# DeltaNet layer turned by half an iteration, with loaded tap diagonals, more state buffers and one more TensorE tap at the end of each ConvFFN

## The edit

Stage A is split into a projection and a convolution. Iteration `it` now convolves head `it` and then projects head `it + 1`; iteration 0 projects head 0 first. The 15 diagonals of a head are loaded from a tensor in HBM by GpSimd's queue, after the last convolution of the head before, where ScalarE built them. The last head has two more state buffers, laid over the diagonals, and there is a fourth buffer for the output gate (`g_Z`); `g_OS` is laid over `g_ON`. The last two of the 22 chunks of each ConvFFN take four taps on TensorE instead of three. Weights of a head are in the load order one iteration earlier.

```diff
-        return [("gdnG", l)] * (it == 0) + [("gdnA", l, it)] * (it < HEADS) + [("gdnD", l, 0)] * (it == 6)
+        return [("gdnG", l), ("gdnA", l, 0)] * (it == 0) + [("gdnA", l, it + 1)] * (it + 1 < HEADS) + [("gdnD", l, 0)] * (it == 6)
...
+def g_a_parts(it):
+
+    return [("proj", 0)] * (it == 0) + [("conv", it)] + [("proj", it + 1)] * (it + 1 < HEADS)
+
+
+def na_steps(it):
+    return sum(len(G_PROJ if part == "proj" else G_CONV) for part, _ in g_a_parts(it))
...
-        out.append((NA, A(l, it)))
+        out.append((na_steps(it), A(l, it)))
...
-        self.dcwT_d = di("dcwT", [128, 120])
+        self.dn_diag = di("dn_diag", [8, 128, 15 * 128])
...
+    def g_state(self, h, i):
+
+        slot = i // 2
+        return self.g_SFL[slot - 2] if h == HEADS - 1 and slot >= 2 else self.g_SFA[slot % 2]
...
-    return [(dr, 1) for dr in range(3)] + ([(1, 0)] if c < 8 else [])
+    return [(dr, 1) for dr in range(3)] + ([(1, 0)] if c < 8 or c >= NCH - 2 else [])
...
+    def g_A(l, it):
+        for part, h in g_a_parts(it):
+            yield from g_proj(l, h) if part == "proj" else g_conv(h)
...
-        for n, (j, tt) in enumerate(G_PROJ):
-            t0, t1 = TILES[tt]
-            for m in range(2 * n, min(2 * n + 2, 15)):
-                w = (m // 5) * 40 + h * 5 + m % 5
-                dg = act.activation(M.g_DG[:, m, :], M.ident, AF.Copy, scale=M.dcwT[:, w:w + 1])
-            if n == 7:
-                dg.then_inc(*S("g_dg").inc(h))
+        for j, tt in G_PROJ:
...
-            new, old = M.g_SFA[slot % 2], M.g_SFI if i == 0 else M.g_SFA[((i - 1) // 2) % 2]
+            new, old = M.g_state(h, i), M.g_SFI if i == 0 else M.g_state(h, i - 1)
             dve.wait_ge(*S("g_e_ps").at(h, i))
-            if i % 2 == 0 and (slot >= 2 or h > 0):
+            if i % 2 == 0 and slot >= 2 and h == HEADS - 1:
+                dve.wait_ge(*S("g_conv_ps").at(h, 2, 1))
+            elif i % 2 == 0 and (slot >= 2 or h > 0):
...
+    def gdnI(l, it):
+
+        for h in [0] * (it == 0) + [it + 1] * (it + 1 < HEADS):
+            pool.wait_ge(*(S("g_conv_ps").at(h - 1, 2, 1) if h else S("g_cpz").at()))
+            pool.dma_start(out=M.g_DG.rearrange("p m n -> p (m n)"), in_=M.dn_diag[h]).then_inc(*S("g_dg").inc(h, by=16))
```

More of the change, by code:

```diff
@@ L198, in last_reader @@
         return (ld[0][:-1] + "I", ld[1], 0)
-    if ld[0] in ("gdnA", "mlA"):
-        return (ld[0][:-1] + "I", ld[1], ld[2])
+    if ld[0] == "gdnA":
+        return ("gdnI", ld[1], max(ld[2] - 1, 0))
+    if ld[0] == "mlA":
+        return ("mlI", ld[1], ld[2])
     if ld[0] in ("gdnD", "mlD") and ld[2] == 0:
@@ L265 @@
 B_STEPS = _b_steps()
-NA, NB, NC, ND, NG = len(G_PROJ) + len(G_CONV), len(B_STEPS), 3 * NTI + 7, 16, 12
+NB, NC, ND, NG = len(B_STEPS), 3 * NTI + 7, 16, 12
 G_PRE = ("G", "V0", "M", "Q")
@@ L421, in __init__ @@
         self.ml_normT = sb("ml_normT_s", [128, 1])
-        self.dcwT = sb("dcwT_s", [128, 120])
         self.lmask = sb("lmask_s", [128, 7, 128], BF16)
@@ L511, in _gdn @@
         assert off >= 1536
+        o_dg = off
         self.g_DG, = many(1, [15, 128], BF16)
+        self.g_SFL = [cv(o_dg + 256 * i, [2, 128])[0] for i in range(2)]
         self.g_TH = many(2, [512])
@@ L519, in _gdn @@
         self.g_V = many(3, [8, 128], BF16)
-        self.g_Z = many(3, [NT], BF16)
+        self.g_Z = many(4, [NT], BF16)
         self.g_SEL, = many(1, [16, 128], BF16)
@@ L547, in _gdn @@
         self.g_Sb, self.g_RP, self.g_VN = many(3, [2, 128], BF16)
-        self.g_OS, = many(1, [512])
         self.g_SSB, = many(1, [8])
         self.g_SSQ, self.g_TQ, self.g_RI = many(3, [8])
+        o_on = off
         self.g_ON, = many(1, [8, 128], BF16)
+        self.g_OS = cv(o_on, [512])[0]
         self.g_OG = many(4, [NT], BF16)
@@ L904, in g_gates, with g_proj @@
         yield
-    def g_A(l, h):
+    def g_proj(l, h):
         slot, ready = slot_of(M, S, ("gdnA", l, h))
@@ L920, in g_A, with g_conv @@
             yield
+    def g_conv(h):
         pe.wait_ge(*S("g_dg").at(h))
@@ L1536, in g_C @@
                     act.wait_ge(*S("g_o_ps").at(h, i))
-                sf = two(M.g_SFA[(i // 2) % 2])
+                sf = two(M.g_state(h, i))
                 if i % 2 == 1:
@@ L1882, in g_A, with g_conv @@
                 dve.wait_ge(*S("g_zt").at(h, tt))
-                dve.scalar_tensor_tensor(M.g_Z[h % 3][:, t0:t1], M.g_TH[tt], 1.0, M.freed_by("g_z", h, tt)[:],
+                dve.scalar_tensor_tensor(M.g_Z[h % 4][:, t0:t1], M.g_TH[tt], 1.0, M.freed_by("g_z", h, tt)[:],
                                          ALU.add, ALU.mult).then_inc(*S("g_z").inc(h, tt))
             yield
+    def g_conv(h):
         for st in G_CONV:
@@ L2021, in g_C @@
         dve.wait_ge(*S("g_ot_ps").at(h))
-        dve.scalar_tensor_tensor(M.g_OG[h % 4], t[:].bitcast(BF16), M.g_nw[:, 0:1], M.g_Z[h % 3], ALU.mult,
+        dve.scalar_tensor_tensor(M.g_OG[h % 4], t[:].bitcast(BF16), M.g_nw[:, 0:1], M.g_Z[h % 4], ALU.mult,
                                  ALU.mult).then_inc(*S("g_og").inc(h))
@@ L2319, in fnet1 @@
         pool.dma_start(out=M.lmask[:].rearrange("p a b -> p (a b)"), in_=M.lmask_d).then_inc(*S("ld_pool").inc(by=16))
-    stages = dict(fnet1=fnet1)
+    def gdnI(l, it):
+        for h in [0] * (it == 0) + [it + 1] * (it + 1 < HEADS):
+            pool.wait_ge(*(S("g_conv_ps").at(h - 1, 2, 1) if h else S("g_cpz").at()))
+            pool.dma_start(out=M.g_DG.rearrange("p m n -> p (m n)"), in_=M.dn_diag[h]).then_inc(*S("g_dg").inc(h, by=16))
+    stages = dict(fnet1=fnet1, gdnI=gdnI)
     load_fnet(0)
@@ L2345, in gdnI @@
             sp.wait_ge(*S("g_sf").at(h, 2 * slot + 1))
-            sp.dma_start(out=M.nsd[slot, h], in_=M.g_SFA[slot % 2]).then_inc(*S("g_nsd%d" % (slot % 2)).inc(h, slot, by=16))
+            sp.dma_start(out=M.nsd[slot, h], in_=M.g_state(h, 2 * slot)).then_inc(*S("g_nsd%d" % (slot % 2)).inc(h, slot, by=16))
     def mlI(l, it):
@@ L2384, in sp_program @@
                                     (M.cbT, M.cbT_d), (M.mpar, M.mpar_d), (M.msel, M.msel_d), (M.ml_normT, M.ml_normT_d),
-                                    (M.dcwT, M.dcwT_d), (M.gpar, M.gpar_d), (M.keep, M.keep_d), (M.selcol, M.selcol_d))):
+                                    (M.gpar, M.gpar_d), (M.keep, M.keep_d), (M.selcol, M.selcol_d))):
         sp.dma_start(out=dst[:], in_=src).then_inc(*S("ld_sp").inc(i, by=16))
@@ L2501, in _prep @@
     shared["dn_wg"] = wg.reshape(1024, 192)
-    shared["dcwT"] = np.ascontiguousarray(np.moveaxis(_fm(f("dn_conv_w")[0]), 1, 2)).reshape(128, 120)
+    taps5 = _fm(f("dn_conv_w")[0])
+    dia = np.zeros((8, 128, 15, 128), np.float32)
+    row = np.arange(128)
+    for j in range(3):
+        for tap in range(5):
+            dia[:, row, j * 5 + tap, row] = taps5[:, tap, j * 8:j * 8 + 8].T
+    shared["dn_diag"] = dia.reshape(8, 128, 1920)
     gp = np.zeros((4, 32, 2), np.float32)
```

## The computation

```python
qkv, z, gates = jnp.split(h @ w_in, ...)
qkv = jax.nn.silu(dwconv_seq(qkv, conv_w))            # 5 taps over the sequence
q = l2norm(q) * (DN_DK ** -0.5); k = l2norm(k)
# gdn_chunked: chunks, both directions
a_mat = jnp.where(strict, (kb @ k.T) * decay, 0.0) + eye
u = triangular_solve(a_mat, v * beta); w = triangular_solve(a_mat, kb * exp(gc))
def step(s, xs):                                      # sequential over the chunks
    v_new = u_n - w_n @ s
    o_n = qd_n @ s + qk_n @ v_new
    s = s * exp(gl_n) + kd_n.T @ v_new
    return s, o_n
o = rmsnorm(o_f + o_b, norm_g) * jax.nn.silu(z)
y = o @ w_out
# ConvFFN: 3x3 depthwise convolution of the gate half on a 64-wide grid
g = dwconv_grid(g, conv_w) + conv_b;  y = (silu(g) * a) @ w_down
```

## The kernel as it stood

| | before |
|---|---|
| time, median of 3 runs (lowest to highest) | 2609.08 us (2607.29 to 2768.21) |
| the profiled execution's own time | 2605.99 us |
| its span on the core shown | 2604.4 us |
| TensorE (PE) busy | 2151.8 us, 83% |
| VectorE (DVE) busy | 1669.0 us, 64% |
| ScalarE (ACT) busy | 1172.7 us, 45% |
| GpSimd (POOL) busy | 119.2 us, 5% |
| share of the chain that ended last | PE 68%, DVE 12%, ACT 8%, issue 7%, DMA 4% |
| granted TensorE clock, by core | 0.904 to 0.913 |

### Profiler output for the unedited kernel

One profiled execution on the slowest core, in us unless ns is written; L12 is line 12 of the kernel. 1 busy time (PEld: TensorE's weight loads), 2 busy tenths in 40 slices (PEclk: granted clock), 3 DMA queues, 4 the chain that ended last, 5 costly groups with the idle time before them and its releaser, 6 DMA issues.

```text
span 2604.4 us, 41920 instructions; the slowest of 8 cores (2589.8 to 2604.4 us)
## 1 busy us (share of the span) xinstructions
PE 2151.8 (83%) x14072; PEld 1116.0 (43%) x14072; DVE 1669.0 (64%) x2463; ACT 1172.7 (45%) x2563; POOL 119.2 (5%) x185
## 2 busy tenths in 40 slices
PE   1999999777677777666899978779589997989997
PEld 0644443334444444344344434444334443834443
DVE  0227887556666666575788775545578876058886
ACT  2435332645555545453633253765663325254322
POOL 1010000000000000000000000000000000000000
PEclk9999999978888888876999996888799999999999
DMA  9996433233313331423533213534453335312321
GB/s 184 135 147 93 74 65 51 38 46 51 58 28 56 46 53 26 71 42 67 94 62 65 51 33 52 86 61 82 80 91 61 65 61 87 66 31 40 72 45 65
DMA packets 100700, 174.72 MB, mean 67 GB/s; under 512 B 7312, under 2 KB 80016, under 8 KB 93840
## 3 DMA queue, kind: packets, MB, share of 16 engines
q0 software_dynamic: 82288, 154.35, 36.7%
q1 hardware_dynamic: 18208, 17.68, 2.4%
HBM read 315.86 MB, written 10.50 MB: 125 GB/s over the span
## 4 chain that ended last, share of the span: by engine, by line
PE 68%; DVE 12%; ACT 8%; issue 7%; DMA 4%; DVEq 0%; POOL 0%; ACTq 0%; POOLq 0%; SPq 0%
PE ps L780 12%; PE ps L797 11%; PE ps L839 8%; PE ps L814 5%; PE ps L918 4%; PE ps L744 4%; PE ps L1202 4%; PE ps L856 3%; PE ps L764 2%; DVE scr L1967 2%; DMA scr<-w_ada 2%; PE ps L947 2%; PE ps L725 1%; PE ps L1000 1%; PE ps L1014 1%
## 5 line engine op out<-in xcount | busy, mean ns | idle before, releaser
L1789 DVE SCALAR_TENSOR_TENSOR scr<-scr,cwT_s 128x1024 f32<-128x1024 bf16 x408 | 523.8, 1284 | 34.9 <-DVE scr L1789 1.4
L1382 ACT ACTIVATE scr<-scr,cbT_s 128x1024 f32<-128x1024 f32 x88 | 101.2, 1150 | 391.3 <-DVE scr L1789 391.3
L1708 DVE SCALAR_TENSOR_TENSOR X<-ps,MOD,X 128x512 f32<-128x512 f32 x160 | 118.5, 748 | 184.2 <-PE ps L765 106.5
L1401 ACT CAST scr<-ps 128x512 bf16<-128x512 f32 x176 | 103.1, 588 | 238.9 <-PE ps L797 238.9
L797 PE MATMUL ps<-H,slot 128*128 128x512 bf16 x736 | 171.1, 386 | 13.0 <-ACT H L1343 13.0
L780 PE MATMUL ps<-H,slot 128*128 128x512 bf16 x736 | 171.5, 387 | 9.2 <-DVE scr L1775 9.2
L1359 ACT ACTIVATE scr<-X 128x512 bf16<-128x512 f32 x144 | 89.5, 627 | 172.3 <-DVE X L1708 128.1
L918 PE MATMUL ps<-H,slot 128*128 128x512 bf16 x512 | 150.2, 448 | 13.6 <-DMA slot<-dn_wh 6.1
L780 PE MATMUL ps<-H,scr 128*128 128x512 bf16 x672 | 154.8, 384 | 3.3 <-DVE scr L1775 3.3
L797 PE MATMUL ps<-H,scr 128*128 128x512 bf16 x672 | 153.7, 382 | 3.6 <-ACT H L1343 3.6
L814 PE MATMUL ps<-scr 128*128 128x512 bf16 x592 | 145.7, 384 | 6.3 <-ACT scr L1406 6.3
(11 more groups left out here) (321 smaller groups left out, 3687.4 us busy)
## 6 DMA issues: line engine op xcount, KB each, us to landing
slot<-w_ada POOLq DMA_DIRECT2D x38, 1024.0 KB, 11.7
slot<-w_up POOLq DMA_DIRECT2D x23, 1024.0 KB, 9.4
scr<-w_up POOLq DMA_DIRECT2D x21, 1024.0 KB, 12.6
scr<-w_down POOLq DMA_DIRECT2D x24, 448.0 KB, 6.9
scr<-w_ada POOLq DMA_DIRECT2D x10, 1024.0 KB, 21.4
slot<-dn_wh POOLq DMA_DIRECT2D x8, 1024.0 KB, 10.2
slot<-ml_wh POOLq DMA_DIRECT2D x8, 896.0 KB, 8.9
slot<-tab POOLq DMA_DIRECT2D x5, 1024.0 KB, 12.6
```

The costliest lines, as they stand in the source:

```text
L1708: return dve.scalar_tensor_tensor(M.X[:, oc, t0:t1], p[:], gate[:, oc:oc + 1], M.X[:, oc, t0:t1], ALU.mult, ALU.add)
L1789: dve.scalar_tensor_tensor(acc, gp[:, dr:dr + 16, dc:dc + 64], M.cwT[:, w:w + 1], base, ALU.mult, ALU.add).then_inc(*S("ffn_tap").inc(l, c ...
```

## Timing with the edit

The edit hardly moved the run time (-0.42%).

| | before | after |
|---|---|---|
| time, median (lowest to highest) | 2608.92 us of 7 runs (2603.79 to 2768.21) | 2598.49 us of 7 runs (2593.30 to 2749.24) |
| ratio to before, 95% interval | | 0.9958 [0.9946, 0.9970] |
| the profiled execution's own time | 2605.99 us | 2595.1 us |
| its span on the slowest core | 2604.4 us | 2593.4 us |
| PE / DVE / ACT busy | 2151.8 / 1669.0 / 1172.7 us | 2127.6 / 1656.9 / 1140.4 us |

The change is worth 0.4%, 10 to 11 us; 22 us had been forecast. Some executions of either kernel are 4% to 6% longer, at a lower granted clock on one die; the medians and highest values include them, the ratio does not. The slowest core is another one after (core 4) than before (core 7), so the stretches are compared as means over all eight cores of the profiled execution.

A forecast was written before the change was run, and what follows sets the result against it. The prediction took the in-order weave of projection and convolution, triangular solve and scan to bound a DeltaNet iteration, with no engine full. Its terms, -14 + 8 - 7 - 15 + 6 = -22 us, gave 2587 us from 2609, range 2553 to 2617.

The forecast's parts named there:

- A projection moves from iteration 7 to iteration 0: -14 and +8 us: DeltaNet layer: iteration 7 loses a head's projection, 14 us less; iteration 0 gains one, 8 us more, partly filling idle TensorE.
- 2.5 us for each of iterations 1 to 6, 15 in all: DeltaNet iterations 1 to 6: dense projection work beside the solve's latency-bound end saves 2.5 us each; the least certain term.
- its way to the slower side: DeltaNet: VectorE and ScalarE work coincides, diagonal loads delay weight loads; eight iterations grow 6 us, about 2640 us; chance 0.07.
- 7 us from the wait for the stored state in the last iteration: Last DeltaNet iteration: the chain waits 7 us for the stored state; the new buffers take that away.
- ScalarE's 6 us of diagonals per iteration are worth little: DeltaNet: 120 diagonals cost ScalarE 0.4 us each, 6 us per iteration; ScalarE isn't the bound, so little gain.
- The extra taps cost 6 us: End of each ConvFFN: one tap more in two chunks, 4 matmuls x 4 layers x 0.384 us, 6 us more.
- Everything else stays: Outside the DeltaNet layer: the change acts almost only in that layer; apart from the ConvFFN taps no term was given.

## Afterwards

### Why the prediction had the sign and not the size

**The main cause of the outcome.** The half turn shortens iterations 1 to 5 and 7 of the DeltaNet layer by 40 us together and gives 22 of them back in iterations 0 and 6, the greater part, 12.8 us, because TensorE waits for two weight loads in iteration 6: 20.2 us as a mean of the eight cores, where it had waited 2.1. Five more go to the extra ConvFFN tap. What is left is 10 us of 2609 (ratio 0.9958 [0.9946, 0.9970]). With only the order of loads and of the next layer's ada products mended, iteration 6 fell from 110.0 to 90.6 us and the kernel to 0.9913 of the one before; with the half turn alone the kernel took 0.9937 of it, no worse than with all parts, so the gain is the half turn's.

Point by point:

- *A projection moves from iteration 7 to iteration 0: -14 and +8 us.* Right: -16.6 and +8.9 us. With the projection a wait of TensorE for the last head's weights left the start of iteration 7, 4.0 us as a mean of the eight cores; up to that much of the 16.6 is this wait, which the prediction did not name.
- *2.5 us for each of iterations 1 to 6, 15 in all.* This step failed, in the part that put iteration 6 with the others. Iteration 6 came out 15.3 us worse than forecast (12.8 lost instead of 2.5 gained), iterations 1 to 5 came out 10.9 us better (23.4 us gained instead of 12.5); that the sum missed by only 4.4 us is luck. The prediction looked at which engine does what and not at the weight loads, their three slots and their one queue. Since the weights of the last head, head 7, are now read at the end of iteration 6, beside the output projection's weights (`dn_wo`, read all through it) and one ada matrix, no slot is free for the second ada matrix, and TensorE waits 10.6 us for it on core 7. And since head 7's weights are now issued just ahead of `dn_wo`, that lands 17.2 us after its issue instead of 10.7, and TensorE waits 11.1 us for it instead of 4.2. The prediction named late weight loads as its way to the slower side, but as a matter of the diagonal loads: with the diagonals built by ScalarE again, iteration 6 still took 108.7 us. (Its price for that way, about 2640 us, does not add up either: eight times 6 us on 2609 are 2657.) With `dn_wo` issued ahead of head 7's weights, during iteration 5, and ada products moved to later boundaries, TensorE waited for no load in iteration 6. The Trainium skill, "DMA: Bandwidth & Descriptors", section "Rules for kernel authors", says to issue a DMA early and wait for it late; the trace agrees.
- *7 us from the wait for the stored state in the last iteration.* This step failed as well: the mechanism was right and the size wrong. Iteration 9 gained 1.4 us, and lost it again in the run without the new buffers (27.4 us against 25.8). The 6.95 us that the chain of waits showed run from the issue of the store, with two scan steps beside it; VectorE's own idle time was 3.38 us on core 7, and 1.35 of them are the ordinary wait for TensorE. The idle time was the price, and the chain's length a bound.
- *ScalarE's 6 us of diagonals per iteration are worth little.* Right: with the diagonals back on ScalarE the ratio to the kernel before was 0.9964 [0.9949, 0.9978], not to be told from 0.9958.
- *The extra taps cost 6 us.* Right: the four ConvFFN took 5.1 us more in the trace, and 4.8 less again without the tap.
- *Everything else stays.* The mLSTM layer took 2.6 us more and the first Fourier layer, which is ahead of all changes, 1.9. Over eight profiled executions of these kernels the mLSTM layer ranged from 367.4 to 372.3 us with the same instructions, so this is taken for scatter of single executions; what sets it stays open.

Taken together, the miss of 12 us is 5.6 from the stored state, 4.4 from iterations 1 to 6 (-15 against -10.6) and about 5 from layers that the change does not touch, less about 3 from terms that came out better.

**What in the half turn helps** is shown in part. In iterations 1 to 5 TensorE's busy time, as a mean of the eight cores, fell by 5.7, 2.4, 1.9, 3.2 and 0.8 us, 14.0 of the 23.4 us, for the same work. In iterations 1 to 4 the granted clock rose with it, from 0.83 and 0.84 to between 0.86 and 0.90 (the level of 2.4 GHz is 1, that of 1.2 GHz is 0.5); in iteration 5 it stayed at 0.85. So more than half of the gain goes with the same matmuls run at the upper level for more of the time. That this is the cause is not shown: the projection's dense matmuls now stand at the end of the iteration, beside the latency-bound solve, and no run moved the work and held the clock.

### What to carry to other kernels

When work moves from one iteration to another, follow the buffers too: write down, for each iteration, which load holds which slot, where its last reader stands and which load goes ahead of it in the queue. A last reader that moved to the end kept the slot from the next load here, a load that was not urgent went ahead of one that was, and a third of the 40 us gained was lost in one iteration. Price a wait for a DMA by the idle time of the engine that waits, less what it would wait for anyway, and not by the length of the DMA's piece in a chain of waits. Parts that ride along with a change are worth a run of their own: of the four here the half turn carried the gain, the state buffers gave 1.4 us, the diagonals nothing beyond iteration 0, and the taps cost 5 us.

### What the runs showed of the hardware

A long wait was followed by a lower clock, but not by a longer iteration. After the wait of 10.6 us the clock granted to the first 8 us of iteration 7 was 0.57, near the lower level, against 0.79 in the same 8 us with another order of loads, where the longest wait there was 4.2 us, for ScalarE (first row: changed kernel; then the kernel with the other order of loads; columns: start and end, length, busy us and instructions of PE, PEld, DVE, ACT and POOL, granted clock, DMA share, GB/s; core 7 both):

```profile
1047.00:1055.00 8.00, 6.73 (x45) 2.87 (x43) 3.80 (x9) 3.92 (x11) 0.88 (x1) 0.57 1.15 156
```

```profile
1024.00:1032.00 8.00, 5.66 (x31) 2.60 (x31) 4.82 (x12) 4.32 (x12) 0.00 (x0) 0.79 1.17 177
```

The Trainium skill, "TensorE: Matmul & The Clock Gate", section "HAM oscillation — how this bites in real kernels", describes waits for a DMA after which TensorE starts again at its lower clock; the two rows agree. Iteration 7 as a whole took 71.0 us with the waits and 71.1 without, as means of the eight cores. The latter has one ada product more in it, so what the lower clock cost is not isolated. Nor does it take so long a wait: in the kernel before the change these 8 us had 0.50, around a wait of 3.1 us for ScalarE and one of 6.1 us for a load.
